# A two-layer hybrid decoder on one core: mixer and top-k reordered, weight chunks of half the rows and twice the columns

## The chip, the core and the metric

The kernel runs on one core of a Trainium2 chip. Five engines work side by side: TensorE (PE), VectorE (DVE), ScalarE (ACT), GpSimd (POOL) and SyncE (SP); 16 DMA engines move data between HBM and the on-chip memory. The metric is the device time of one execution in microseconds (us), lower is better.

## The reference

Two layers, each a mixer of four head groups and a product-key expert layer (PEER), over 256 tokens of width 1024, all in float32. The last lines are the part that moves the data: each token picks 8 x 16 experts of 16384, and each expert is a row of `exp_u` and a row of `exp_v`, 4 KB each.

```python
for l in range(DEPTH):                       # 2
    h = _rmsnorm(x, norm_mix[l])
    z = h @ w_in[l]                          # 1024 x 2464
    oa = differential attention(aq, ak, av)  # "diff"
    ob = latent attention(cq, ckv, kpe)      # "mla"
    oc = spatial gating(zc)                  # "sgu"
    od = dilated attention(dq, dk, dv)       # "dil"
    x = x + concat(norm(oa), norm(ob), norm(oc), norm(od)) @ w_out[l]
    x = x + _peer(_rmsnorm(x, norm_ffn[l]), peer_w_q[l], ...)
def _peer(h, w_q, sub_keys, exp_u, exp_v):
    s = (h @ w_q) . sub_keys                 # 8 heads x 2 halves x 128 keys
    sv, si = top_k(s, 16)
    top, pos = top_k(sv[0] + sv[1], 16)      # 16 x 16 candidates per head
    a = gelu(h . exp_u[eidx])                # 128 experts per token
    return sum(softmax(top) * a * exp_v[eidx])
```

## The kernel before

The 256 tokens are two tiles of 128 (t = 0, 1), so there are four (layer, tile) units. The program is a row of five steps. Step n computes the mixer and the top-k of unit n ("pre") and, interleaved, works off the picks of unit n-1 ("gat"); step 0 has no picks of an earlier unit, step 4 has nothing else. Step 0 also makes `z` of the second tile of layer 0 ("next z"), so step 1 has no `z` of its own. At the end of each step every engine waits for all others (`step_done`).

A pick is one expert per token. POOL gathers its 128 rows of `exp_u` and, two picks behind, of `exp_v` (`fetch_u`, `fetch_v`), 0.524 MB each, into 8 slots. DVE multiplies the `u` rows with the normalised input and sums (`dot_pick`), ACT makes gelu, weight and a diagonal matrix (`weigh_pick`), PE adds diagonal x `v` rows into PSUM (`sum_pick`, two matmuls of 512 columns). `u` of pick p+8 is fetched once the dot of pick p is done, `v` of pick p+8 once PE has summed pick p, and POOL issues `u` and `v` in one fixed order, so the later of the two conditions holds up both.

How many picks each engine works off between two pieces of the mixer is a table, `PACE_BY_POINT`: at a point DVE goes on to that count, ACT stays one behind, PE two. After the top-k of a unit its own first 20 picks (`AHEAD`) are worked off inside the same step, at the counts of `PACE_AHEAD`.

Weights come through a ring of 4 places (`ring`), in step 0 with 6 spare places in the slots of the picks (`rows_uv`), which are free there. A chunk is 1024 rows x 308 columns of `w_in` or x 256 columns of `w_out` and `w_q`; in memory one partition's piece of one row is contiguous, so a chunk is 1024 packets of 1232 or 1024 bytes. SP loads chunks when their place is free (`wait_used`), and at the end of a step the first four chunks of the next.

Order of the mixer: `z` 0 to 7, with the scores of diff after `z` 5; scores of dil; probabilities of diff turned (transposed) and weighed with the values ("pv"); mla turned and scored; dil turned and weighed; sgu; mla turned and weighed; norms; output projection (`proj`); norm and gain of the result (`h2`), turned; queries (`peerq`) and key scores (`keys`); top-k on DVE. In step 0 the next z pieces stand between these: 0 after the scores of dil, 1 after those of mla, 2 and 3 before the mixed result is turned, 4 after the projection, 5 to 7 after the first keys. Top-k runs in two halves of four heads. After each half's expert numbers (`experts_ready`) DVE waits for the exponentials of the gates from ACT (`gates_exped`) before it goes on. POOL starts to fetch a unit's picks when the first half is ready; in step 0 it also waits until the last `peerq` has used the spare places.

## Time and profile before

| | before |
|---|---|
| median of 3 runs | 1652.15 us (1650.92 to 1655.59) |
| the profiled execution's own time | 1653.65 us |
| its span, first to last instruction | 1651.8 us |
| PE / DVE / ACT / POOL busy | 81% / 58% / 38% / 59% |
| moved by DMA | 609.44 MB, mean 369 GB/s |
| of these the gathers | 536.94 MB, 147456 packets |

The profiled execution is one run of its own; its span leaves 1.85 us outside the first and last instruction. Busy shares are averages over five steps with different limits. The DMA share in the stage views is the mean busy share of the 16 DMA engines, and slightly over 1 where they are full.

### The profile page before, as it was taken

The page shows a single profiled execution, that of the slowest core. Times are in us where ns is not written, and L with a number is a line of the kernel's source. Part 1 is how long each engine was busy: PE and PEld are TensorE (multiplying, and loading weights), DVE is VectorE, ACT ScalarE, POOL GpSimd, SP SyncE. Part 2 cuts the span into 40 slices and gives each one's busy share as a digit, 9 for nine tenths or more (in the row PEclk, how much of TensorE's full clock was granted, in tenths as well). Part 3 has the DMA queues.
Part 4 walks back from the last instruction along what each step waited for, and adds up shares of the span by engine and source line. Part 5 has one row for each costly group of instructions (what it writes and reads, how often), then busy time and mean ns, then how long its engine had stood idle before and what let it go on. Part 6 is the DMA issues. An engine that isn't in the chain of part 4 may idle for free. (4 is left out here: it accounts for less than half of the span.)

```text
span 1651.8 us, 15427 instructions
## 1 busy us (share of the span) xinstructions
PE 1330.7 (81%) x4028; PEld 668.4 (40%) x4028; DVE 966.3 (58%) x2547; ACT 635.2 (38%) x2016; POOL 971.9 (59%) x1030
## 2 busy tenths in 40 slices
PE   5887778789977679988996779978998787777776
PEld 4666223355632235444552235535563332222222
DVE  1527855745594955456576684564559695444444
ACT  2521334544343343445333343444434343333332
POOL 0001777647666666556666567554756777777772
PEclk9999899889999899989999899998999899999999
DMA  9152999979999999999999999998999999999996
GB/s 333 57 191 76 399 409 409 388 293 392 404 397 407 409 383 397 400 407 369 402 402 402 409 381 395 398 407 316 393 405 398 399 409 411 409 409 409 409 409 265
DMA packets 209926, 609.44 MB, mean 369 GB/s; under 512 B 18352, under 2 KB 76976, under 8 KB 209840
## 3 DMA queue, kind: packets, MB, share of 16 engines
q0 software_dynamic: 147456, 536.94, 82.3%
q1 hardware_dynamic: 60112, 69.14, 12.1%
q10 hardware_dynamic: 2272, 2.39, 0.5%
q8 instruction: 34, 0.56, 0.1%
q14 instruction: 52, 0.43, 0.1%
...
## 5 line engine op out<-in xcount | busy, mean ns | idle before, releaser
L721 PE MATMUL pe_sum<-rows_uv,diag 128*128 128x512 f32 x2048 | 990.7, 624 | 255.3 <-DMA rows_uv<-in_experts_v,expert 141.2
L970 DVE SCALAR_TENSOR_TENSOR rows_uv<-rows_uv,h_bank 128x1024 f32<-128x1024 f32 x512 | 607.9, 1219 | 277.3 <-DMA rows_uv<-in_experts_u,expert 260.1
L1310 POOL DMA_INDIRECT rows_uv<-in_experts_u,expert x512 | 483.6, 945 | 417.5 <-DVE expert L1289 158.4
L721 PEld LDWEIGHTS pe_sum<-rows_uv,diag 128*128 128x128 f32 x2048 | 377.3, 196 | 820.9 <-issue 604.8
L1321 POOL DMA_INDIRECT rows_uv<-in_experts_v,expert x512 | 487.8, 953 | 234.4 <-issue 124.9
L496 ACT ACTIVATE gelus<-dots 128x1 f32<-128x1 f32 x512 | 102.1, 199 | 570.8 <-DVE rows_uv L970 567.6
L507 ACT ACTIVATE diag<-id_sb,weights 128x128 f32<-128x128 f32 x512 | 205.6, 402 | 27.9 <-PE pe_sum L721 11.7
L501 ACT ACTIVATE weights<-gelus,gate 128x1 f32<-128x1 f32 x512 | 150.7, 294 | 16.6
L833 PE MATMUL s_bank<-ring,hT 128*128 128x308 f32 x320 | 88.8, 433 | 1.6 <-ACT hT L554 1.6
L833 PEld LDWEIGHTS s_bank<-ring,hT 128*128 128x128 f32 x320 | 62.5, 196 | 30.6 <-issue 11.5
L595 ACT ACTIVATE z<-s_bank 128x308 f32<-128x308 f32 x24 | 10.2, 424 | 115.1 <-PE s_bank L833 115.1
L932 PEld LDWEIGHTS s_bank<-hT,ring 128*128 128x128 f32 x448 | 51.1, 192 | 3.9 <-issue 2.9
L932 PE MATMUL s_bank<-hT,ring 128*128 128x128 f32 x448 | 51.3, 275 | 0.8 <-ACT hT L677 0.8
L1227 DVE MAX8 rot<-z 128x8 f32<-128x128 f32 x128 | 27.7, 279 | 38.2 <-ACT z L686 38.0
L915 PE MATMUL v_bank<-ring,hT 128*128 128x256 f32 x224 | 49.5, 379 | 0.0
L1207 DVE TENSOR_TENSOR x<-x,v_bank 128x512 f32<-128x512 f32 x8 | 5.5, 688 | 73.8 <-PE v_bank L915 73.8
L1102 DVE SCALAR_TENSOR_TENSOR scores<-v_bank,mask_sb 128x512 f32<-128x512 f32 (+1 forms) x30 | 17.5, 585 | 52.3 <-PE v_bank L805 51.9
L915 PEld LDWEIGHTS v_bank<-ring,hT 128*128 128x128 f32 x224 | 42.6, 190 | 8.3 <-issue 2.9
L970 DVE DVE_READ_ACCUMULATOR rows_uv<-rows_uv,h_bank 128x1 f32 x512 | 42.0, 82 | 0.0
L1063 DVE TENSOR_TENSOR rot<-z,rope_sb 128x64 f32<-128x64 f32 (+1 forms) x12 | 2.5, 207 | 61.4 <-ACT z L595 61.3
L1044 DVE TENSOR_SCALAR ms<-sumsq 128x1 f32<-128x1 f32 (+2 forms) x27 | 4.4, 163 | 54.7 <-ACT scores L542 31.0
L1229 DVE FIND_INDEX8 top_i<-rot,z 128x8 uint32<-128x128 f32 x128 | 34.1, 285 | 0.0
...
## 6 DMA issues: line engine op xcount, KB each, us to landing
...
rows_uv<-in_experts_u,expert POOLq DMA_INDIRECT x512, 10.8
rows_uv<-in_experts_v,expert POOLq DMA_INDIRECT x512, 10.9
...
rows_uv<-in_w_out SPq DMA_DIRECT2D x2, 1024.0 KB, 13.4
...
```

Of the source, the lines that this page charges most:

```text
L496: A.activation(gelus[:, p:p + 1], dots[:, p:p + 1], ACT.Gelu_apprx_tanh).then_inc(dot_gelud, 1)
L501: A.activation(weights[:, p:p + 1], gelus[:, p:p + 1], ACT.Copy, scale=gate[:, tile % T, h, k:k + 1]).then_inc(weight_made, 1)
L507: A.activation(diag[:, i % DIAGS, :], id_sb[:, :], ACT.Copy, scale=weights[:, p:p + 1]).then_inc(diag_made, 1)
L721: last = nc.tensor.matmul(pe_sum[c][:, :], diag[:, i % DIAGS, :], rows_uv[:, 1, p % SLOTS, c * CH:(c + 1) * CH], start=(p == PE_SLOTS[0]), ...
L833: last = nc.tensor.matmul(bank[:, 0:WC], left[:, k, :], chunk[:, k, :], start=(k == 0), stop=(k == KC - 1))
L915: last = nc.tensor.matmul(bank[:, half * HALF:(half + 1) * HALF], hT[:, k, :], chunk[:, k, :], start=(k == 0), stop=(k == KC - 1))
L932: last = nc.tensor.matmul(bank[:, i * P:(i + 1) * P], chunk[:, k, i % 2 * P:(i % 2 + 1) * P], hT[:, k, :], start=(k == 0), stop=(k == KC - 1))
L970: V.scalar_tensor_tensor(rows_uv[:, 0, b, :], rows_uv[:, 0, b, :], 1.0, h2_bank[:, :], ALU.mult, ALU.mult, accum_out=dots[:, p:p + 1]).the ...
L1227: ins = V.max(vals[:, part], src)
L1229: ins = V.max_index(numbers[:, part], vals[:, part], src)
L1310: G.indirect_dma_start(rows_uv[:, 0, b, :], None, experts_u, bass.IndirectOffsetOnAxis(ap=expert[:, tile % T, p:p + 1], axis=0)).then_inc( ...
L1321: G.indirect_dma_start(rows_uv[:, 1, b, :], None, experts_v, bass.IndirectOffsetOnAxis(ap=expert[:, tile % T, p:p + 1], axis=0)).then_inc( ...
```

## The change

Nothing of what is computed changes; two multiplications are applied elsewhere.

- Chunks: 512 rows x 616 columns of `w_in`, x 512 columns of `w_out` and `w_q`. Bytes are the same, packets are 2464 and 2048 bytes and half as many. Two `z` pieces now need the same two chunks, and the places of both come free after the second. The projection writes 512 columns per matmul instead of 256.
- Norms: PE turns `x` itself; the factor of the norm is applied where ACT empties the `z` banks. The same is done for `h2` (gain in DVE right after the projection, the norm's factor where ACT empties the key scores).
- Mixer order: `z` 6, then mla turned and scored, `z` 7, scores of dil, and then the three groups turned and weighed in a row: diff, mla (with sgu behind it), dil.
- Next z in step 0: 0 and 1 before the mixed result is turned, 4 after the projection, 5 to 7 after the first keys, 2 and 3 after the last keys. The chunks of `w_q` for the last `peerq` lie in the ring, so POOL waits in step 0 for next z 7 alone. The first chunks of step 1 (`w_out`) are loaded after the last `peerq` and next z 3.
- Top-k: four parts of two heads (`PARTS`) instead of two of four. `AHEAD` is 28 instead of 20, and the pace tables are new: 30 counts lie between the points z5 and mixT (57 to 87), 37 before (42 to 79).

```diff
-    HALF = CH // 2
+    KH = KC // 2
...
-    AHEAD = 20
+    AHEAD = 28
...
+    PARTS = 4
+    PART = PICKS // PARTS
+    PACE_AHEAD = {(1, "top"): 1, (1, "pairs"): 4, (1, "onehot"): 7, (2, "top"): 10, (2, "pairs"): 13, (2, "onehot"): 16,
+                  (3, "top"): 19, (3, "pairs"): 22, (3, "onehot"): 25}
...
-        jobs = [("cT",)] + of("diff") + of("dil") + [("pv", "diff")] + of("mla")
-        jobs += [("pv", "dil"), ("sgu",), ("pv", "mla"), ("proj", 0), ("proj", 1)]
+        jobs = [("cT",)] + of("diff") + of("mla") + of("dil")
+        jobs += [("pv", "diff"), ("pv", "mla"), ("sgu",), ("pv", "dil"), ("proj", 0), ("proj", 1)]
...
-        jobs += [("qkT", "dil")] + more(0) + turn("diff")
-        jobs += [("mlaT", 0), ("mlaT", 1)] + more(1) + turn("dil") + turn("mla") + more(2, 3)
+        jobs += [("qkT", "dil")] + turn("diff") + turn("mla") + turn("dil") + more(0, 1)
...
-                return w[layer:layer + 1].rearrange("o (k p) n -> p (o k) n", p=P)[:, :, first:first + n]
+                return w[layer:layer + 1].rearrange("o (k p) n -> p (o k) n", p=P)[:, c % 2 * KH:c % 2 * KH + KH, first:first + n]
             if c < NW:
-                return cols(w_in, c * WC, WC)
-            c -= NW
-            return cols(w_out if c < 4 else w_q, c % 4 * HALF, HALF)
+                return cols(w_in, c // 2 * 2 * WC, 2 * WC)
+            return cols(w_out if c < NW + 4 else w_q, (c - NW) % 4 // 2 * CH, CH)
...
-            n = WC if c < NW else HALF
+            n = 2 * WC if c < NW else CH
+            return places[place][:, 0:KH * n].rearrange("p (k n) -> p k n", k=KH)
...
-                        sp.wait_ge(mix_done, 1)
+                        sp.wait_ge(mix_done, 2)
...
-                            wait_used(sp, NW + 2 + place if both else NW + 4 + place)
+                            wait_used(sp, (NW + 6, NW + 7, 2, 3)[place] if both else NW + 4 + place)
...
-                        act.wait_ge(rstd_ready, power_at("mix_in") + 1)
-                        own.go(A.activation(wide[:, t, :], x[:, t, :], ACT.Copy, scale=rstd[:, 0:1]), h_ready)
...
+                                if c == 0:
+                                    act.wait_ge(rstd_ready, power_at("mix_in") + 1)
+                                own.go(A.activation(z[:, c * WC:(c + 1) * WC], take("z", c)[:, 0:WC], ACT.Copy, scale=rstd[:, 0:1]), s_emptied)
...
-                        if j == 0:
-                            empty_next(*range(5, NW))
+                            if j == c == 0:
+                                act.wait_ge(rstd_ready, power_at("ffn") + 1)
+                            own.go(A.activation(by_half[:, 4 * j:4 * j + 4, c, :], bank[:, :].rearrange("p (h n) -> p h n", h=4), ACT.Copy,
+                                                scale=rstd[:, 11:12]), s_emptied)
+                        empty_next(*((5, 6, 7) if j == 0 else (2, 3)))
...
-                    weigh_until(this, PACE_AHEAD["pairs1"] - ACT_LAG)
-                    exp_gates(1)
+                    for part in range(1, PARTS):
+                        weigh_until(this, PACE_AHEAD[part, "pairs"] - ACT_LAG)
+                        exp_gates(part)
...
-                            for k in range(KC):
-                                last = nc.tensor.matmul(bank[:, half * HALF:(half + 1) * HALF], hT[:, k, :], chunk[:, k, :],
-                                                        start=(k == 0), stop=(k == KC - 1))
+                            for k in range(KH):
+                                last = nc.tensor.matmul(bank[:, :], hT[:, half * KH + k, :], chunk[:, k, :],
+                                                        start=(half == k == 0), stop=(half == 1 and k == KH - 1))
...
+                        next_z(*((5, 6, 7) if j == 0 else (2, 3)))
...
+                        own.link(V.tensor_tensor(wide[:, t, cols], x[:, t, cols], ffn_gain[:, cols], ALU.mult), h2_ready)
...
-                    for part in range(2):
+                    for part in range(PARTS):
...
+                        top16([(top_v[:, i, :], top_i[:, i, :], key_scores[:, i, :]) for i in range(2 * h0, 2 * h0 + 2 * ph)])
+                        between("top")
...
+                            if pre and tile == this and p % PART == 0:
+                                pool.wait_ge(experts_ready, p // PART + 1)
...
-                        pool.wait_ge(s_filled, S_AT["peerq", 1] + 1)
-                    pool.wait_ge(experts_ready, 1)
+
+                        pool.wait_ge(s_filled, S_AT["next z", NW - 1] + 1)
```

ACT in step 0, from the first `peerq` to the exponentials of the gates; before:

```order
L682 ACTIVATE scores<-s_bank 128x512 [waits s_filled_0]
L686 ACTIVATE z<-s_bank 128x4x128 [waits s_filled_0] x2
L603 ACTIVATE z<-s_bank 128x308 [waits s_filled_0] x3
L682 ACTIVATE scores<-s_bank 128x512 [waits s_filled_0]
L686 ACTIVATE z<-s_bank 128x4x128 [waits s_filled_0] x2
L694 ACTIVATE gate<-gate 128x64 [waits shifted_0]
```

and now:

```order
L686 ACTIVATE scores<-s_bank 128x512 [waits s_filled_0]
L692 ACTIVATE z<-s_bank,rstd 128x4x128 [waits rstd_ready_0,s_filled_0]
L692 ACTIVATE z<-s_bank,rstd 128x4x128 [waits s_filled_0]
L606 ACTIVATE z<-s_bank,rstd 128x308 [waits s_filled_0] x3
L686 ACTIVATE scores<-s_bank 128x512 [waits s_filled_0]
L692 ACTIVATE z<-s_bank,rstd 128x4x128 [waits s_filled_0] x2
L606 ACTIVATE z<-s_bank,rstd 128x308 [waits s_filled_0] x2
L700 ACTIVATE gate<-gate 128x32 [waits shifted_0]
L709 ACTIVATE h_bank<-wide,rstd 128x512 x2
```

The exponentials of part 0 (`gate<-gate`) stood behind the last key scores and now stand behind the emptying of next z 2 and 3 as well (the last `z` row, x2).

PE in step 1, from the scores of mla or dil on (`pe_sum` rows are picks, two matmuls each; `scores` rows turn probabilities; `values` rows weigh them); before:

```order
L721 MATMUL pe_sum<-rows_uv,diag 128x512 x4
L767 MATMUL s_bank<-id_sb,mq 96x128 x4
L767 MATMUL s_bank<-id_sb,mk 96x128 x4
L721 MATMUL pe_sum<-rows_uv,diag 128x512 x2
L805 MATMUL v_bank<-kT_mla,qT_mla 128x256 x4
L721 MATMUL pe_sum<-rows_uv,diag 128x512 x2
L767 MATMUL s_bank<-id_sb,scores 128x128 x8
L826 MATMUL v_bank<-values_dil,z 128x64 x8
L721 MATMUL pe_sum<-rows_uv,diag 128x512 x4
L897 MATMUL v_bank<-z,sgu_sb 128x64 x4
L721 MATMUL pe_sum<-rows_uv,diag 128x512 x4
L767 MATMUL s_bank<-id_sb,scores 128x128 x8
```

and now:

```order
L774 MATMUL s_bank<-id_sb,z 128x128 x4
L728 MATMUL pe_sum<-rows_uv,diag 128x512 x4
L812 MATMUL v_bank<-kT_dil,qT_dil 128x256 x4
L728 MATMUL pe_sum<-rows_uv,diag 128x512 x4
L774 MATMUL s_bank<-id_sb,scores 128x128 x8
L833 MATMUL v_bank<-values_diff,z 128x64 x8
L728 MATMUL pe_sum<-rows_uv,diag 128x512 x4
L774 MATMUL s_bank<-id_sb,scores 128x128 x8
L833 MATMUL v_bank<-values_mla,z 128x64 x8
L900 MATMUL v_bank<-z,sgu_sb 128x64 x4
L728 MATMUL pe_sum<-rows_uv,diag 128x512 x4
L774 MATMUL s_bank<-id_sb,scores 128x128 x8
```

The scores of mla moved ahead of the first turning, sgu (`sgu_sb`) follows the weighing of mla at once, and between the last scores and the last weighing there are 6 picks.

PE at the end of step 0, from the projection on; before:

```order
L915 MATMUL v_bank<-rows_uv,hT 128x256 x16
L915 MATMUL v_bank<-ring,hT 128x256 x16
L833 MATMUL s_bank<-rows_uv,wide 128x308 x8
L767 MATMUL s_bank<-id_sb,wide 128x128 x8
L932 MATMUL s_bank<-hT,ring 128x128 x32
L941 MATMUL s_bank<-keys_sb,scores 128x128 x8
L833 MATMUL s_bank<-rows_uv,wide 128x308 x24
L932 MATMUL s_bank<-hT,rows_uv 128x128 x32
L941 MATMUL s_bank<-keys_sb,scores 128x128 x8
```

and now:

```order
L774 MATMUL s_bank<-id_sb,wide 128x128 x8
L918 MATMUL v_bank<-rows_uv,hT 128x512 x8
L918 MATMUL v_bank<-ring,hT 128x512 x8
L843 MATMUL s_bank<-rows_uv,wide 128x308 x8
L774 MATMUL s_bank<-id_sb,wide 128x128 x8
L934 MATMUL s_bank<-hT,rows_uv 128x128 x32
L943 MATMUL s_bank<-keys_sb,scores 128x128 x8
L843 MATMUL s_bank<-rows_uv,wide 128x308 x24
L934 MATMUL s_bank<-hT,ring 128x128 x32
L943 MATMUL s_bank<-keys_sb,scores 128x128 x8
L843 MATMUL s_bank<-ring,wide 128x308 x16
```

The last row but two of before, next z 5 to 7, keeps its place; next z 2 and 3 (`ring,wide`) now close the step.

## Rows read from the trace of the kernel before

**Rows 1.** Windows view, five stages: length, busy us by engine, granted clock, DMA share, GB/s.

```profile
0.00:160.00 160.00, 124.41 (x613) 96.68 (x613) 62.07 (x272) 47.33 (x131) 0.94 (x7) 0.97 0.49 163
160.00:525.00 365.00, 290.15 (x865) 139.75 (x865) 233.19 (x603) 147.94 (x472) 245.68 (x259) 0.94 0.99 385
525.00:905.00 380.00, 318.22 (x975) 162.77 (x973) 232.09 (x625) 152.94 (x491) 236.56 (x250) 0.96 1.02 397
905.00:1300.00 395.00, 338.82 (x1048) 176.68 (x1049) 246.24 (x640) 164.22 (x523) 246.38 (x260) 0.96 1.00 389
1300.00:1636.00 336.00, 253.56 (x519) 90.36 (x517) 187.24 (x393) 120.67 (x394) 242.34 (x257) 0.97 1.03 409
```

**Rows 2.** Windows view, the stretches in which the DMA engines ran short after the first gather.

```profile
160.00:170.00 10.00, 0.00 (x0) 0.00 (x1) 7.89 (x36) 1.85 (x7) 7.56 (x9) 0.50 0.76 252
...
350.00:380.00 30.00, 24.92 (x84) 14.84 (x85) 13.97 (x31) 15.84 (x55) 15.00 (x17) 0.83 0.68 227
590.00:600.00 10.00, 5.83 (x12) 2.02 (x10) 3.24 (x10) 1.92 (x6) 4.64 (x6) 0.94 0.84 301
750.00:770.00 20.00, 19.22 (x58) 9.54 (x58) 12.55 (x31) 10.26 (x39) 12.87 (x14) 0.96 0.92 323
980.00:1000.00 20.00, 18.37 (x52) 8.78 (x51) 12.51 (x30) 9.21 (x29) 12.21 (x14) 0.99 0.91 338
1130.00:1160.00 30.00, 24.25 (x95) 15.40 (x94) 17.52 (x33) 14.84 (x46) 13.90 (x16) 0.89 0.77 263
```

**Rows 3.** Timeline view of PE in step 0: start, duration, instruction, idle time before it.

```profile
18.54 19.81 PE L833 MATMUL s_bank<-ring,hT 128*128 128x308 f32 x64 [1.56 <-ACT hT L554]
...
67.47 6.82 PE L833 MATMUL s_bank<-ring,wide 128*128 128x308 f32 x16
...
97.21 1.25 PE L767 MATMUL s_bank<-id_sb,wide 128*128 128x128 f32 x8
...
132.33 12.68 PE L833 MATMUL s_bank<-rows_uv,wide 128*128 128x308 f32 x48 [0.18 <-issue]
144.84 7.31 PE L932 MATMUL s_bank<-hT,rows_uv 128*128 128x128 f32 x64
152.93 1.68 PE L941 MATMUL s_bank<-keys_sb,scores 64*128 64x128 f32 x16 [0.78 <-ACT scores L682]
```

**Rows 4.** Timeline view of DVE around the first top-k.

```profile
132.89 0.87 DVE L1227 MAX8 rot<-z 128x8 f32<-128x128 f32 x4 [12.51 <-ACT z L686]
...
149.10 0.23 DVE L1264 TENSOR_TENSOR gate<-mk 128x64 f32<-128x64 f32 x1
...
150.62 1.23 DVE L1280 TENSOR_TENSOR scores<-iota,mq 128x1024 f32<-128x1024 f32 x1
...
158.42 0.25 DVE L1289 TENSOR_SCALAR expert<-mq,lay 128x64 uint32<-128x64 f32 x1
...
164.29 1.22 DVE L970 SCALAR_TENSOR_TENSOR rows_uv<-rows_uv,h_bank 128x1024 f32<-128x1024 f32 x1
```

**Rows 5.** Timeline view of SP's queue at the end of step 0.

```profile
114.42 16.30 SPq L475 DMA_DIRECT2D ring<-in_w_out  x4
```

**Rows 6.** Timeline view of DVE in the mixer of step 1.

```profile
272.34 1.22 DVE L970 SCALAR_TENSOR_TENSOR rows_uv<-rows_uv,h_bank 128x1024 f32<-128x1024 f32 x1 [1.33 <-DMA rows_uv<-in_experts_u,expert]
...
358.01 0.42 DVE L1134 TENSOR_TENSOR wide<-v_bank,rden_dil 128x256 f32<-128x256 f32 x1 [5.57 <-PE v_bank L826]
364.69 1.24 DVE L1185 SCALAR_TENSOR_TENSOR wide<-v_bank,col,z 128x64 f32<-128x64 f32 x4 [6.26 <-PE v_bank L897]
365.97 1.22 DVE L970 SCALAR_TENSOR_TENSOR rows_uv<-rows_uv,h_bank 128x1024 f32<-128x1024 f32 x1
```

**Rows 7.** DMA view, 630 to 670 us: queue, packets, MB, share of 16 engines.

```profile
q0 software_dynamic: 3264, 11.88, 75.6%
q1 hardware_dynamic: 3264, 3.96, 27.7%
```

**Rows 8.** Page part 5: the dot of one pick.

```profile
L970 DVE SCALAR_TENSOR_TENSOR rows_uv<-rows_uv,h_bank 128x1024 f32<-128x1024 f32 x512 | 607.9, 1219 | 277.3 <-DMA rows_uv<-in_experts_u,expert 260.1
```

More of the change, by code:

```diff
@@ L629, in scalar_program @@
                     exps("diff")
-                    if both:
-                        act.wait_ge(next_rstd, 1)
-                        own.go(A.activation(wide[:, 1, :], x[:, 1, :], ACT.Copy, scale=rstd[:, NEXT:NEXT + 1]), next_h)
+                    empty_z_until(7 * WC)
+                    at("mlaT")
+                    for j, dst in enumerate((qT["mla"][0:MQ, :, :], kT["mla"][0:MQ, :, q_at])):
+                        bank = take("mlaT", j)[0:MQ, :].rearrange("p (b q) -> p b q", b=4)
+                        own.go(A.activation(dst, bank, ACT.Copy), s_emptied)
+                    at("mla")
+                    exps("mla")
                     empty_z_until(IN_W)
+                    own.go(A.activation(values["dil"][:, t, :], z[:, Z_DV:Z_DV + GROUP], ACT.Copy), values_ready)
                     if both:
@@ L639, in scalar_program @@
                                                 scale=col[:, C_MIX + k:C_MIX + k + 1]), s_emptied if k % 4 == 3 else scalar_step)
-                    own.go(A.activation(values["dil"][:, t, :], z[:, Z_DV:Z_DV + GROUP], ACT.Copy), values_ready)
                     queries_keys("dil")
@@ L846, in tensor_program @@
                         if not z_kept:
[L847 to L850 removed]
+                            z_chunk_of("z", c, "hT", hT)
                         if c == 4:
```

252 lines of the change are left out of this document (117 added, 135 removed).

## The prediction, made before the changed kernel ran

> **What bounds the kernel now.** I read the windows view by steps first [rows 1], its last two numbers: before 160 us the 16 DMA engines are half empty (163 GB/s), afterwards they carry 385, 397, 389 and, where only picks are left, 409 GB/s. The reader is to see that no engine is the limit after 160 us; the gathers are. One pick is 2 x 0.524 MB, 2.56 us at 409 GB/s. So the time is the moment of the first gather (159 us, behind the expert numbers at 158.42 [rows 4]), plus the bytes after it, plus the time in which the DMA engines ran short, plus a tail of some 15 us that the change leaves alone. What ran short, against 410 GB/s: 365 x 25/410 = 22.3, 380 x 13/410 = 12.0 and 395 x 21/410 = 20.2 us in the three steps, 55 us together. I then looked at shorter windows for where that is [rows 2]: 3.9 us at the start, 13.4 at 350, 2.7 at 590, 4.2 at 750, 3.5 at 980 and 10.8 at 1130; 38.5 us. The other 16 are small losses, most of them where weights and gathers share the engines (397 GB/s).
>
> The gaps at 350, 750 and 1130 (28.4 us) all lie in the mixer. From the dot at 272.34 to the one at 365.97 DVE did 26 picks in 93.6 us, where the DMA engines need 66.6: 27 us late, with eight slots of cover. Just ahead of the second dot it waited 5.57 us for the weighed values of dil and 6.26 us for sgu [rows 6].
>
> **Step 0.** PE has the same work as before, in another order. It starts some 2 us earlier than 18.54 [rows 3]: it need not wait for the norm, though z 0 now needs two chunks. It had few holes, ended its keys at 152.93 + 1.68 = 154.6, and I expect its end between 155 and 158, since the same holes in the mixer remain (and with them a slower piece: 6.82 us for the first next z, where 48 matmuls took 12.68, 4.2 for each 16). Counted back from 156: next z 2 and 3 8.4, keys 1.7 and a wait 0.8, peerq 7.3, next z 5 to 7 12.7 [rows 3], so the first keys are there at 125 instead of 132.2. DVE needed 25.5 us from its first MAX8 to the expert numbers of a half [rows 4]. A quarter halves all but the 1.5 us of small index steps between 149.10 and 150.62 (and a few like them): 14.3 us. First expert numbers at 140, first gather at 141; POOL's other condition, next z 7, is met at 138. That is **18 us earlier**.
>
> Two things take most of it back. The four `w_out` chunks of step 1 were issued from 114.42 to 130.7 [rows 5], ahead of the gathers, while the DMA engines idled; now they wait for the last peerq and next z 3, 148 us and later, and fall among the gathers: 4.19 MB, **+10.2**. And the gate exponentials: DVE reaches `gates_exped` at 140, but ACT first empties next z 2 and 3, at 156. DVE, and behind it all further top-k parts and every dot, stands for 16 us; the first dot comes at 156.5 plus a quarter's first top-k (4.9), 161.5 to 164.5, where it was 164.29 [rows 4]. The gathers run on without dots until the slots are full: 14 transfers and the four chunks are 11.5 MB, 28 us, so the engines are fed until 169. Then DVE has three parts and 28 dots: 3 x 14.3 + 28 x 1.22 [rows 8] = 77 us, the gathers 28 x 2.56 = 72. I take **+3** for slots that fill late, with 0 (the chunks cover it) and +8 (DVE's 16 us less half its cover) as bounds. Step 0 in sum: -18 + 10.2 + 3 = **-5**, bounds -10 and +3.
>
> **Packets.** From 630 to 670 us each queue sent 3264 packets, one for one [rows 7]. A gather packet averages 3640 bytes and 0.756 x 40 x 16 / 3264 = 148 ns of an engine, a weight packet 1213 bytes and 54.3 ns. That is 0.0387 ns a byte and 7.3 ns a packet. After 160 us 36 chunks of 1024 packets are loaded; half as many packets are 18432 fewer, x 7.3 / 16 = 8.4 us. I take **-8**, bounds 0 and -12 (all the small losses but four). It lies on the path, because there the DMA engines are full.
>
> The Trainium skill speaks against this term: DMA: Bandwidth & Descriptors, section Specifications, has 512 bytes as the smallest transfer for line rate, and 1232 is above it. By that rule the term would be 0 and the sum 8 us higher; the trace disagrees so far, since the fit of the two packet kinds leaves 7.3 ns.
>
> With one packet of each in turn, a chunk of 2464-byte packets also takes 40% of the bandwidth instead of 25% (2464 of 6104 bytes, 1213 of 4853), so a pair of chunks lands in some 16 us. Two z pieces and 8 picks take 26 us; the pairs are there in time, and I cost the coarser ring at nothing. If it failed, PE would stand up to 10 us per pair, of which the slots cover all.
>
> **The mixer in steps 1 to 3.** I followed the new order by hand for step 1, with the durations of before. From count 57 to 86 are 29 picks, 74 us of gathers. DVE has 29 dots (34 us), some 31 us of its own mixer work, and waits for PE seven times, about 30 us: 3 for the scores of diff, 2.5 of mla, 7 of dil (PE sums picks 71 to 73 first), 6.5 for pv diff (PE waits there for a diagonal that ACT makes only behind the exponentials of dil), 5 each for pv mla and pv dil, 1 for sgu. Sum 96 us, 22 late, where before was 27. The waits move, the 6.26 for sgu goes, and 5 us are gained. The gap of 13.4 shrinks by that, that of step 3 (same lengths) too, and that of step 2 (tile 0, half the keys) by 2: **-12**. Bounds: -25 (lateness under the cover of the slots, the three gaps all but gone) and +8 (2 to 3 us more in each, as the pick just behind the exponentials of dil already costs 4).
>
> **Ends of the steps.** At 590 and 980 POOL has fetched all that it may and waits for the barrier [rows 2]. Now the last DVE piece before it is the end of a part and three dots, about 1.5 us more. Three such barriers count: **+4**, bounds 0 and +8. **Top-k behind step 3's mixer.** Where no weights are loaded beside it (unit 3), 77 us of DVE stand against 72 us of gathers, and three picks come only every 8 us: by hand up to 18 us late where 11 were covered. **+5**, bounds 0 and +8. In the other steps 5 MB of `w_in` (12 us) cover it. The shorter norm chains gain nothing, since the picks go on beside them. The 512-column matmuls write the same columns: nothing.
>
> **The sum.** 1653.65 - 5 - 8 - 12 + 4 + 5 = 1637.6 for the profiled execution. It was 1.5 us above the median of 1652.15, so 1636 for the median.
>
> **Rivals.** (a) The mixer's waits only change place, as lateness of 26 or 27 remains: no -12, **1648**. For it: I followed the order for one step only, and five of the seven waits remain. Against: sgu. (b) The lateness falls under the cover: -25 in place of -12 and a little from the barriers, **1620**. For it: three scorings now lie ahead of all turning. (c) DVE becomes the bound of every top-k: it waits for ACT's exponentials four times per unit instead of twice, each with a change of ACT's table, and 28 dots stand between. If a part takes 16.5 us instead of 14.3 and each dot group starts behind a wait, a unit's stretch is 85 us and not 77, so 13 over the 72. Four times 5 beyond what covers it, on a mixer that gains nothing, is 1648 + 20 = **1668**. It decides from 80 us per stretch on. For it: 77 us are already over the 72. Against: 12 us of weights cover two of the four. (d) Larger packets bring nothing: **1644**. By the page's rule above it would be so; the trace's fit speaks against it.
>
> **How the numbers follow.** The sum 0.41, (a) 0.17, (b) 0.16, (c) 0.17, (d) 0.09. A measurement of this kernel tells some 0.3% from no change, 1647 to 1657. Faster: most of the sum (0.34), all of (b), half of (d) and a third of (a): 0.61. Same: 0.04 of the sum, half of (a), the rest of (d): 0.18. Slower: 0.21, which is (c) and the upper ends of the others. The range takes in (b) with its own spread and reaches halfway to (c): 1614 to 1660.
>
> **What would show it.** First gather at 138 to 144 and first dot at 161 to 165, with DVE idle 16 us ahead of `gate_sum`. Weight packets near 100 ns and 402 GB/s or more where they share the engines. Gaps in the mixers of steps 1 and 3 of 5 to 9 us, with DVE waiting longest for pv diff. A second look at the stretches behind 940 and 1330 tells (c) from the sum. It would be wrong if PE in step 0 ended past 160, or if z pieces waited for chunks.

## The result and the profile after

The changed kernel takes 1682.4 us (median of 4 runs, 1680.8 to 1683.3), against 1651.5 us of the kernel before in the same comparison: ratio 1.019, 95% interval 1.016 to 1.022. It is slower by some 31 us where I had forecast 1636, and above the range of 1614 to 1660.

The windows view of the same stretches as in [rows 1], now of the changed kernel. The columns are the stretch, busy time and instructions of PE, its weight loads, DVE, ACT and POOL, PE's granted clock, the share of the DMA engines, and GB/s:

```profile
0.00:160.00 160.00, 127.66 (x564) 93.30 (x565) 50.05 (x220) 43.34 (x123) 8.76 (x15) 0.91 0.43 155
160.00:525.00 365.00, 295.50 (x848) 138.57 (x847) 240.23 (x653) 157.84 (x484) 232.02 (x247) 0.93 0.99 386
525.00:905.00 380.00, 313.93 (x930) 154.59 (x931) 236.42 (x664) 152.03 (x480) 231.60 (x247) 0.94 1.01 393
905.00:1300.00 395.00, 326.33 (x952) 161.16 (x951) 241.17 (x658) 161.39 (x500) 238.94 (x254) 0.94 0.98 378
1300.00:1636.00 336.00, 256.17 (x556) 96.45 (x555) 206.19 (x498) 131.41 (x412) 242.04 (x257) 0.97 1.01 394
```

The last number of a row is to be read first: 155, 386, 393, 378 and 394 GB/s, where 163, 385, 397, 389 and 409 stood. The most telling is the last, since in that stretch no weights are loaded and no mixer runs: only the top-k of unit 3 and picks.

To see where the time goes I took the stretches of 10 us in which less than 385 GB/s flowed and turned each into time lost against 410 GB/s, as in the prediction. A few of the changed kernel:

```profile
390.00:400.00 10.00, 8.44 (x48) 5.90 (x46) 2.88 (x6) 5.05 (x16) 4.77 (x6) 0.93 0.60 175
570.00:580.00 10.00, 6.12 (x8) 2.56 (x9) 9.72 (x39) 2.76 (x10) 5.38 (x6) 0.66 0.85 287
960.00:970.00 10.00, 4.03 (x5) 1.85 (x6) 9.81 (x46) 2.70 (x9) 4.91 (x6) 0.74 0.83 296
1180.00:1190.00 10.00, 7.74 (x30) 5.04 (x31) 0.98 (x3) 4.96 (x15) 3.62 (x4) 0.67 0.76 253
1360.00:1370.00 10.00, 6.39 (x11) 2.83 (x12) 9.72 (x38) 2.99 (x11) 5.63 (x6) 0.66 0.88 312
```

Two kinds are told apart by DVE's column. At 390 and 1180 (mixers of steps 1 and 3) DVE is busy for 2.9 and 1.0 of 10 us: it waits for others. At 570, 960 and 1360 (top-k of units 1, 2 and 3) it is busy for 9.7 or 9.8: it is the bound. Summed up over each profiled execution, in us:

| | before | after | difference |
|---|---|---|---|
| up to 170 us | 13.9 | 3.0 | -10.9 |
| w_out chunks of step 1 among the gathers | no | yes | +10.2 |
| mixers (step 1, 2, 3) | 15.6, 4.2, 10.7 | 14.9, 5.9, 18.4 | +8.7 |
| top-k (units 0 to 3) | 0, 2.7, 3.5, 2.4 | 4.2, 7.1, 7.7, 15.0 | +25.4 |
| all stretches over 385 GB/s | 11.6 | 7.6 | -4.0 |

The sum is +29.4; the spans differ by 1680.7 - 1651.8 = 28.9. So the shortfalls account for the time, and the top-k is the largest item. The 10.2 is a price, not a reading: 4.19 MB at 410 GB/s. The ends of steps at 590 and 980, [rows 2], are counted with the top-k; they cost 2.7 and 3.5 us before, and the ends of the same steps in the changed kernel, at 620 and 1020, 0.7 and 1.0. Of the 15.0 in unit 3, 6.3 lie at 1280 to 1320, around its first quarter, beside which the last picks of unit 2 are worked off. There e1, e6, e7 and e9 below lose 5.4 to 7.0 as well and e3, which has the quarters, nothing. So these do not come from the quarters; which change brings them is not shown.

**Step 0.** The rows of PE that answer to [rows 3] (start, length, line, what is written from what):

```profile
88.69 9.66 PE L843 MATMUL s_bank<-ring,wide 128*128 128x308 f32 x32
98.19 0.60 PE L774 MATMUL s_bank<-id_sb,wide 128*128 128x128 f32 x4
...
131.30 1.68 PE L943 MATMUL s_bank<-keys_sb,scores 64*128 64x128 f32 x16 [0.78 <-ACT scores L686]
133.41 12.68 PE L843 MATMUL s_bank<-rows_uv,wide 128*128 128x308 f32 x48 [0.43 <-ACT z L692]
145.93 7.31 PE L934 MATMUL s_bank<-hT,ring 128*128 128x128 f32 x64
...
156.11 8.53 PE L843 MATMUL s_bank<-ring,wide 128*128 128x308 f32 x32 [0.42 <-ACT z L692]
```

The mixed values are turned at 98.19, before at 97.21, although next z 2 and 3 (8.5 us) are no longer ahead of them. They now end PE's step at 164.6, where I expected 155 to 158. And DVE, against [rows 4]:

```profile
133.84 0.87 DVE L1232 MAX8 rot<-z 128x8 f32<-128x128 f32 x4 [12.23 <-ACT z L692]
...
148.16 0.24 DVE L1292 TENSOR_SCALAR expert<-mq,lay 128x32 uint32<-128x32 f32 x1
165.42 0.19 DVE L1295 TENSOR_REDUCE gate_sum<-gate 128x2 f32<-128x32 f32 x1 [17.02 <-ACT gate L700]
...
170.93 1.22 DVE L971 SCALAR_TENSOR_TENSOR rows_uv<-rows_uv,h_bank 128x1024 f32<-128x1024 f32 x1
```

The first quarter takes 14.3 us from its first MAX8 to the step that makes the expert numbers (133.84 to 148.16), as forecast; what is late is its start, since PE ends the first keys at 133 and not at 125. The expert numbers are there at 148.4, the first gather starts at 149.3 (forecast 138 to 144). Then DVE stands 17.02 us for ACT's exponentials; I had said 16. The first dot is at 170.93 instead of 161.5 to 164.5.

**A quarter of top-k.** The expert numbers of the third and fourth quarter of unit 3, and the first of the dots between:

```profile
1381.40 0.24 DVE L1292 TENSOR_SCALAR expert<-mq,lay 128x32 uint32<-128x32 f32 x1
...
1382.32 0.87 DVE L1232 MAX8 rot<-z 128x8 f32<-128x128 f32 x4
...
1387.18 1.22 DVE L971 SCALAR_TENSOR_TENSOR rows_uv<-rows_uv,h_bank 128x1024 f32<-128x1024 f32 x1
...
1407.26 0.24 DVE L1292 TENSOR_SCALAR expert<-mq,lay 128x32 uint32<-128x32 f32 x1
```

From one quarter's numbers to the next are 25.86 us. Nine dots are 9 x 1.146 = 10.3 of them (a dot starts 1.146 us behind the one before), so a quarter is 15.5 us of DVE, where I had 14.3. Of the difference 0.9 us stand ahead of the next MAX8 (1381.40 to 1382.32: the expert numbers themselves and the sums of the gates), which 14.3, counted from MAX8 to the numbers, left out. DVE waits for nothing in this stretch, for ACT's exponentials neither. Nine picks are 23.0 us of gathers: DVE loses 2.8 us per quarter.

**The mixer of step 1.** The waits view of DVE, which names the waiting line, what it waited for, us in total, times and the longest. First before, 272 to 366 us, the stretch of the 26 picks of the prediction:

```profile
DVE scores L1102 <- PE v_bank L805: 15.7, 5, 6.3
DVE wide L1185 <- PE v_bank L897: 6.3, 1, 6.3
DVE wide L1134 <- PE v_bank L826: 5.6, 1, 5.6
...
DVE wide L1132 <- PE v_bank L826: 4.8, 1, 4.8
DVE cT L1079 <- PE v_bank L767: 2.5, 1, 2.5
```

The same 26 picks in the changed kernel, 317 to 411 us:

```profile
DVE scores L1103 <- PE v_bank L812: 18.9, 5, 10.0
DVE wide L1133 <- PE v_bank L833: 9.1, 1, 9.1
DVE wide L1135 <- PE v_bank L833: 7.5, 2, 4.3
DVE cT L1080 <- PE v_bank L774: 2.5, 1, 2.5
...
DVE wide L1187 <- PE v_bank L900: 0.5, 1, 0.5
```

Before, these waits are 15.7 + 6.3 + 5.6 + 4.8 + 2.5 = 34.9 us; after, 38.5. The 26 picks take 92.1 us (dots at 318.58 and 410.69) where they took 93.6. The one for sgu went from 6.3 to 0.5 as forecast, and the others grew by more: the scores from 15.7 to 18.9 (the longest, dil, 10.0 instead of the 7 that I had), the weighed values of diff from 4.8 to 9.1 (I had 6.5).

### The profile page after: what moved, and what is told of

Same layout as the page of the kernel before. It is cut to its first block and busy times, and to the rows that moved or that the text cites. A ratio compares the mean times of both kernels' runs of the same rounds, so it can differ in the third digit from the quotient of the medians.

```text
span 1680.7 us, 15456 instructions
## 1 busy us (share of the span) xinstructions
PE 1347.1 (80%) x3900; PEld 653.7 (39%) x3900; DVE 993.5 (59%) x2731; ACT 657.9 (39%) x2036; POOL 965.6 (57%) x1030
## 3 DMA queue, kind: packets, MB, share of 16 engines
q1 hardware_dynamic: 31440, 69.14, 10.9%
## 5 line engine op out<-in xcount | busy, mean ns | idle before, releaser
L728 PE MATMUL pe_sum<-rows_uv,diag 128*128 128x512 f32 x2048 | 1002.5, 632 | 277.0 <-ACT diag L511 188.1
L1313 POOL DMA_INDIRECT rows_uv<-in_experts_u,expert x512 | 482.8, 943 | 449.8 <-DVE rows_uv L971 161.5
L728 PEld LDWEIGHTS pe_sum<-rows_uv,diag 128*128 128x128 f32 x2048 | 384.5, 199 | 852.0 <-issue 550.3
L1324 POOL DMA_INDIRECT rows_uv<-in_experts_v,expert x512 | 482.2, 942 | 237.1 <-issue 122.5
L511 ACT ACTIVATE diag<-id_sb,weights 128x128 f32<-128x128 f32 x512 | 205.6, 402 | 25.5 <-PE pe_sum L728 8.9
L843 PE MATMUL s_bank<-ring,hT 128*128 128x308 f32 x320 | 88.7, 433 | 10.2 <-DMA ring<-in_w_in 10.2
L843 PEld LDWEIGHTS s_bank<-ring,hT 128*128 128x128 f32 x320 | 62.4, 196 | 39.2 <-issue 20.2
L598 ACT ACTIVATE z<-s_bank,rstd 128x308 f32<-128x308 f32 x24 | 12.4, 517 | 150.1 <-PE s_bank L843 150.1
L1210 DVE TENSOR_TENSOR x<-x,v_bank 128x512 f32<-128x512 f32 x8 | 5.5, 688 | 85.9 <-PE v_bank L918 85.9
L918 PE MATMUL v_bank<-ring,hT 128*128 128x512 f32 x112 | 49.2, 592 | 0.0
L686 ACT ACTIVATE scores<-s_bank 128x512 f32<-128x512 f32 x8 | 4.8, 597 | 79.6 <-PE s_bank L934 79.6
## 6 DMA issues: line engine op xcount, KB each, us to landing
ring<-in_w_in SPq DMA_DIRECT2D x20, 1232.0 KB, 13.9
```

The source lines that it names most:

```text
L511: A.activation(diag[:, i % DIAGS, :], id_sb[:, :], ACT.Copy, scale=weights[:, p:p + 1]).then_inc(diag_made, 1)
L728: last = nc.tensor.matmul(pe_sum[c][:, :], diag[:, i % DIAGS, :], rows_uv[:, 1, p % SLOTS, c * CH:(c + 1) * CH], start=(p == PE_SLOTS[0]), ...
L843: last = nc.tensor.matmul(bank[:, 0:WC], left[:, k, :], chunks[k // KH][:, k % KH, c % 2 * WC:c % 2 * WC + WC], start=(k == 0), stop=(k == ...
L918: last = nc.tensor.matmul(bank[:, :], hT[:, half * KH + k, :], chunk[:, k, :], start=(half == k == 0), stop=(half == 1 and k == KH - 1))
L1313: G.indirect_dma_start(rows_uv[:, 0, b, :], None, experts_u, bass.IndirectOffsetOnAxis(ap=expert[:, tile % T, p:p + 1], axis=0)).then_inc( ...
L1324: G.indirect_dma_start(rows_uv[:, 1, b, :], None, experts_v, bass.IndirectOffsetOnAxis(ap=expert[:, tile % T, p:p + 1], axis=0)).then_inc( ...
```

## The experiments

All times are medians in us, ratios are against the kernel before of the same comparison (its median was 1651.5 to 1654.3), with 95% intervals. Beside them what a profiled execution of each shows: when the first gather starts, and the shortfalls of the mixers, of the top-k and of the stretches over 385 GB/s (small), read as in the table above:

| kernel | us | ratio | first gather | mixers | top-k | small |
|---|---|---|---|---|---|---|
| before | 1651.5 | | 159.6 | 30.5 | 8.6 | 11.6 |
| changed | 1682.4 | 1.019 (1.016 to 1.022) | 149.3 | 39.2 | 34.0 | 7.6 |
| e1 changed, top-k in two parts | 1659.8 | 1.003 (1.002 to 1.005) | 158.8 | 37.8 | 11.1 | 5.3 |
| e2 before, new chunks | 1649.5 | 0.998 (0.996 to 1.000) | 159.6 | 32.8 | 6.9 | 5.8 |
| e3 before, quarters | 1667.4 | 1.008 (1.006 to 1.010) | 153.1 | 32.3 | 25.8 | 14.2 |
| e4 changed, z 7 earlier | 1677.5 | 1.015 (1.012 to 1.017) | 145.3 | 37.6 | 34.5 | 6.2 |
| e5 changed, early exponentials | 1679.4 | 1.017 (1.014 to 1.020) | 147.4 | 41.9 | 30.5 | 6.8 |
| e6 e1, step 0 as before | 1663.6 | 1.007 (1.005 to 1.010) | 166.6 | 39.2 | 8.0 | 7.5 |
| e7 changed, 38 picks | 1658.8 | 1.004 (1.002 to 1.005) | 147.5 | 46.5 | 7.0 | 6.7 |
| e8 e2, unit 0 in quarters | 1642.6 | 0.994 (0.992 to 0.997) | 152.1 | 42.5 | 5.3 | 6.9 |
| e9 e6, next z in the mixer | 1655.3 | 1.002 (1.000 to 1.003) | 160.9 | 41.3 | 10.7 | 5.5 |
| e10 e8, more picks in mixers | 1639.2 | 0.992 (0.990 to 0.994) | 151.6 | 27.5 | 10.4 | 6.6 |
| e11 e8, sgu first | 1640.7 | 0.993 (0.991 to 0.995) | 149.8 | 34.4 | 8.1 | 5.1 |
| e12 e8, both | 1639.7 | 0.992 (0.989 to 0.994) | 150.0 | 33.0 | 7.5 | 5.7 |

The mixers' column is one execution each and scatters: e2, e3 and e8 have the same mixer in steps 1 to 3 and read 32.8, 32.3 and 42.5. Differences below 10 there are no evidence by themselves. The top-k column is steadier: kernels with halves and 20 picks behind unit 0 read 5 to 11, with quarters and 28 picks 26 to 35.

### e1: the top-k back in two parts

```diff
-    AHEAD = 28
+    AHEAD = 20
...
-    PARTS = 4
+    PARTS = 2
-    PACE_AHEAD = {(1, "top"): 1, (1, "pairs"): 4, (1, "onehot"): 7, ...}
+    PACE_AHEAD = {"top0": 5, "top1": 8, "pairs0": 10, "pairs1": 12, "onehot": 15}
```

> The changed kernel with its top-k in two parts again, as before (first 20 picks beside it instead of 28, the dots between at the old places; the eight picks go to other points); order of the mixer, chunks and step 0 stay changed. Theory A (quarters make DVE the bound of each top-k: 36 us of DMA shortfall lie there after the change, 9 before): -27, and the first gather some 10 us later since a half takes 25 us to its numbers and not 14.3: 1663 to 1668, top-k stretches at 400 GB/s or more. Theory B (the new mixer order is what costs): no gain from this, 1678 to 1692.

1659.8 us, 22.5 below the changed kernel, and the top-k shortfalls are 11.1 instead of 34.0. Theory A holds: quarters with their 28 picks cost most of the loss. The median is even below A's band. I had charged 10 us for the later first gather (158.8 against 149.3), and only 4.9 of them are lost up to 170 us: in both kernels SP issues two `w_out` chunks at 153.3, which e1 loads while it waits for its gathers.

### e2: the new chunks alone

```diff
-                return w[...][:, :, first:first + n]
+                return w[...][:, c % 2 * KH:c % 2 * KH + KH, first:first + n]
-                return cols(w_in, c * WC, WC)
+                return cols(w_in, c // 2 * 2 * WC, 2 * WC)
```

> The kernel before, with the weight chunks of half the rows and twice the columns and nothing else. Theory A (a packet has a fixed price of 7.3 ns of an engine): 4 to 8 us faster, 1643 to 1648, weight packets near 100 ns each. Theory B (the cost goes by bytes alone): 1650 to 1653. A loss would say that pairs of chunks come late and PE waits for them.

The DMA view of this kernel from 625 to 665 us answers to [rows 7]:

```profile
q0 software_dynamic: 3077, 11.21, 70.2%
q1 hardware_dynamic: 2083, 4.98, 32.4%
```

A weight packet has 2391 bytes and takes 0.324 x 640 / 2083 = 99.5 ns, a gather packet 3643 bytes and 146 ns. I had forecast 100 ns. A line through these two leaves 10.7 ns for a packet of no bytes (7.3 before), but it joins two kinds of packet; the line through the two weight packets (1213 bytes 54.3 ns, 2391 bytes 99.5 ns) leaves 7.8. Stretches over 385 GB/s lose 5.8 us instead of 11.6. Of that 3.8 us of time are left (0.9977 x 1652): a gain, but at the edge of what is resolved (the interval ends at 0.9998), and half of my 8. The median, 1649.5, lies in neither theory's band but between them. The smallest packet for line rate of the Trainium skill (DMA: Bandwidth & Descriptors, section Specifications: 512 bytes) would make it nothing; the 99.5 ns and the 5.8 us speak against that for packets of 1232 bytes, the time of the whole kernel is close to either.

### e3: the quarters alone

```diff
-    AHEAD = 20
+    AHEAD = 28
...
+    PARTS = 4
...
-                    for part in range(2):
+                    for part in range(PARTS):
```

> The kernel before, with top-k in four parts (28 picks beside it) and nothing else. Theory A (quarters are the cost): +27 in the top-k stretches of the four units, -7 from an earlier first gather (behind the last peerq, near 152): 1668 to 1675. Theory B (mixer order is the cost): -7 to 0, 1644 to 1652.

0.8% above the kernel before, some 13 us, and just below A's band: the top-k column rises by 17 and not by 27, the first gather is 6.5 earlier, as said. The pace tables change with the parts here as well. So the quarters with 28 picks are slower in either surrounding, and more so in the changed kernel. Theory B falls.

### e4: z 7 ahead of the scores of mla

In step 3 the waits view of the changed kernel from 1090 to 1215 us (of e4 below from 1080 to 1215, as its step 3 starts earlier) has a row that step 1 doesn't have, since there `z` was made in step 0:

```profile
DVE scores L1103 <- PE v_bank L812: 18.6, 5, 9.4
DVE rot L1064 <- ACT z L598: 11.4, 1, 11.4
```

PE reaches z 7 only behind the turning and scoring of mla, and stands 4.8 us for a diagonal on the way. I had followed step 1 and taken step 3 for the same.

```diff
-    BETWEEN = {4: [("qkT", "diff")], 5: [("mq",), ("mkv",)], 6: [("mlaT", 0), ("mlaT", 1)]}
+    BETWEEN = {4: [("qkT", "diff")], 5: [("mq",), ("mkv",)], 7: [("mlaT", 0), ("mlaT", 1)]}
-                        elif c == 6:
+                        elif c == 7:
                             at("mlaT")
```

> The changed kernel with the last piece of z computed ahead of the turning and scoring of mla instead of behind. Theory A (in step 3 DVE waits 11.4 us for that piece because PE stands 4.8 us for a diagonal ahead of it): that wait goes and the shortfall of step 3's mixer (19 us) shrinks by 6 to 8, step 2's by 1 or 2; step 1, where z is kept, is unchanged: 1673 to 1677. Theory B (the waits of the mixer only change place): 1680 to 1684, the scores of mla waited for longer instead.

The time fell by 4.9 (the intervals just overlap), as theory A said, but not for its reason. The same rows of this kernel:

```profile
DVE scores L1102 <- PE v_bank L811: 16.0, 5, 7.9
DVE rot L1063 <- ACT z L598: 12.2, 1, 12.2
```

The wait for z stays, 12.2 us, although PE makes the piece 11.0 us behind z 6 instead of 25.4: the edit moves it forward in DVE's order too, ahead of the scores of mla, so DVE comes to it as much earlier. The mixer of step 3 loses 18.5 instead of 18.4. So theory B holds for the mixer, though not in its words: the scores are waited for less, 16.0 instead of 18.6, and not more. The first gather is at 145.3 instead of 149.3, so the gain, if it is one, lies in step 0, which neither theory named.

### e5: the first exponentials early

```diff
                         empty_next(*((5, 6, 7) if j == 0 else (2, 3)))
+                        if both and j == 0:
+                            exp_gates(0)
+                            copy_h2()
```

> The changed kernel, in step 0 alone with ACT's exponentials of the first quarter (and its copy of h2) ahead of emptying the last keys and next z 2 and 3, so that the 17 us for which DVE stood there go; first dot near 155 instead of 170.9. Theory A (that wait is what made the slots late: shortfalls at 220 and 250 of 4 us): 1677 to 1679. Theory B (the w_out chunks and the eight slots covered it; behind it DVE's parts set the rate): 1681 to 1684.

The edit also moves ACT's copies of h2 (`copy_h2`). The first dot comes at 152.2 instead of 170.9, the first gather at 147.4 instead of 149.3, and the shortfalls at 220 and 250, the 4.2 of theory A, are gone. The time is 3.0 us less, just outside A's band, but the intervals of the two kernels overlap, so the time by itself settles nothing. A wait of 17 us cost some 4 by the shortfalls and 3 by the time: most of it was covered, where the prediction had eight slots and four chunks as the cover and 3 us as the rest.

### e6 and e9: what two pieces do in the mixer's holes

e6 is e1 with next z 2 and 3, the loads and POOL's start in step 0 as before. Next z 0 and 1, which stood in the mixer before, stay behind it, and the pace table is e1's, so e6 differs from e2 in more than the mixer's order:

```diff
-                    next_z(0, 1)
+                    next_z(0, 1, 2, 3)
                     at("mixT")
...
-                        next_z(*((5, 6, 7) if j == 0 else (2, 3)))
+                        next_z(*((5, 6, 7) if j == 0 else ()))
```

> The kernel of e1 (changed mixer and chunks, top-k in two parts) with step 0's order of before: next z 2 and 3 ahead of the mixed values' turning, the w_out chunks of step 1 loaded ahead of the gathers. It differs from e2 in the mixer's order (with the norm steps moved) alone. Theory A (these pieces fit in holes that the new mixer has too): first gather at 159 to 161, w_out no longer among the gathers, 1651 to 1654. Theory B (the new order has no such holes): first gather at 165 to 168, 1656 to 1661. Either way the rest against e2's 1649 is what the mixer's order costs, where I had forecast a gain of 12.

Theory B, without doubt: the first gather is at 166.6, 7 us later than in e2. The time, 1663.6, is above even B's band. PE's timeline:

```profile
88.25 17.86 PE L839 MATMUL s_bank<-ring,wide 128*128 128x308 f32 x64
105.96 0.60 PE L770 MATMUL s_bank<-id_sb,wide 128*128 128x128 f32 x4
```

Four pieces now stand in a row from 88.25 to 106, and only then are the mixed values turned. So I took them apart, as in the kernel before, leaving the new order of the scorings:

```diff
                     score("dil")
+                    next_z(0)
                     turn_and_weigh("diff")
+                    next_z(1)
                     turn_and_weigh("mla")
...
-                    next_z(0, 1, 2, 3)
+                    next_z(2, 3)
```

> The kernel of e6 (1663.6, first gather 166.6) with next z 0 and 1 not behind the mixer but in it, one behind the scores of dil and one behind the weighing of diff, as the kernel before has them; only step 0 has these pieces. Theory A (in the mixer of step 0 PE waits anyway, so two pieces there cost nothing, and behind it the hole holds only two more): the turning of the mixed values starts at 97 to 99 instead of 106, first gather at 158 to 161, 1655 to 1658. PE stays at a granted clock of 0.9 or more between 60 and 100. Theory B (the chain of DVE and ACT through the new mixer is longer by itself): first gather later than 163, 1660 or more.

```profile
74.32 5.78 PE L841 MATMUL s_bank<-ring,wide 128*128 128x308 f32 x16
...
82.22 4.37 PE L841 MATMUL s_bank<-ring,wide 128*128 128x308 f32 x16
...
91.86 8.51 PE L841 MATMUL s_bank<-ring,wide 128*128 128x308 f32 x32
100.21 0.60 PE L772 MATMUL s_bank<-id_sb,wide 128*128 128x128 f32 x4
```

The turning starts at 100.2 instead of 106, the first gather at 160.9 instead of 166.6, the time is 1655.3 instead of 1663.6. Two pieces in the mixer took 10.2 us of PE and moved the end of the weighing by 3.6 (the last piece starts at 91.86 instead of 88.25). Time and first gather are in theory A's bands, the turning is 1.2 us later than A had it, and the granted clock is not at 0.9 from 60 us on (0.74 to 80 us, see the last section). The mixer of step 0 has holes for PE, and a piece there costs little. Behind the mixer there is one more hole, and it is short: in the changed kernel PE starts its two pieces there at 88.69, DVE has the mixed values at 94.57, and PE turns them only at 98.19. So the hole is 5.9 us, less than two pieces. The changed kernel had emptied the holes in the mixer and overfilled this one.

### e7: 38 picks beside the top-k

```diff
-    AHEAD = 28
+    AHEAD = 38
...
-    PACE_AHEAD = {(1, "top"): 1, (1, "pairs"): 4, (1, "onehot"): 7, ...}
+    PACE_AHEAD = {(1, "top"): 2, (1, "pairs"): 6, (1, "onehot"): 10, ...}
```

> The changed kernel with 38 picks instead of 28 beside each top-k, four at each point (ten fewer at z0 to z3 and proj). Theory A (a quarter takes DVE 15.6 us, with 9 dots 26 us where the gathers take 23; with 12 dots 29.4 against 30.7, so the DMA engines are the slower again): the top-k shortfalls go from 27 us to 8 to 12, 1662 to 1668. Theory B (the loss lies in four waits per unit for ACT, or at the barriers, whatever the dots): 1678 to 1684.

1658.8, 23.6 less and below A's band, with the quarters and all their waits for ACT in place. The top-k of unit 3, first with 28 picks (changed kernel), then with 38:

```profile
1322.00:1420.00 98.00, 70.60 (x143) 28.14 (x142) 85.57 (x292) 39.96 (x112) 65.15 (x70) 0.90 0.98 372
```

```profile
1310.00:1420.00 110.00, 84.95 (x177) 34.37 (x175) 95.61 (x309) 48.66 (x140) 81.45 (x87) 0.91 1.03 409
```

DVE is as busy in both, 0.87 of the time, but 409 GB/s flow instead of 372. What counts is how many dots stand beside a quarter: 12 x 2.56 = 30.7 us of gathers against 15.5 + 12 x 1.146 = 29.3 of DVE. Theory A holds and B falls: neither the waits for ACT nor the barriers are the cause. The top-k shortfall that is left (7.0) lies at 1270 to 1300, beside the first quarter of unit 3; units 1 and 2 have none. The mixers lose the most of all here (46.5), as they have fewer picks.

### e8: quarters for unit 0 only, with the early exponentials

```diff
+    def parts(tile):
+        return 4 if tile == 0 else 2
...
+                            if both:
+                                exp_gates(0)
+                                copy_h2()
...
-                    for part in range(2):
+                    for part in range(parts(this)):
```

> The kernel of e2 (before with the new chunks alone), with top-k in quarters in step 0 only, and there the first exponentials early; mixer and all other top-ks as before. Theory A (quarters gain where no gathers run yet, and lose where they do): first gather near 152 instead of 159.6, against e2's 1649 some 6 us less, 1641 to 1645. Theory B (the picks of step 0 then fall short behind DVE's parts): 1648 to 1652.

1642.6, 6.9 below e2 (the intervals just overlap) and 0.6% below the kernel before. Where nothing is gathered yet, smaller parts start the gathers 7.5 us earlier, and the top-k column does not rise (5.3 against 6.9). What the early exponentials alone give here was not measured.

### e10, e11 and e12: the mixer's waits and its picks

e10 moves four picks into the mixer; e11 takes the wait for sgu away; both start from e8.

```diff
-        ("mla", 1), ("dilT", 1), ("pv dil", 2), ("mlaT", 2), ..., ("mixed", 4), ..., ("proj0", 3), ("proj1", 5), ...
+        ("mla", 2), ("dilT", 2), ("pv dil", 3), ("mlaT", 3), ..., ("mixed", 3), ..., ("proj0", 2), ("proj1", 3), ...
```

> The kernel of e8 (1642.6) with four picks more in the mixer (at the turnings and weighings of dil and mla) and four fewer at mixed, proj0 and proj1. Theory A (the mixer's shortfall is its length less its picks x 2.56 us; four more picks take 1.15 us of DVE each, in waits that are there anyway): the shortfalls near 350 and 1130 shrink by 3 to 8 us each, 1632 to 1640. Theory B (each pick makes the mixer longer by PE's 1.9 us of sums and DVE's 1.15, and proj then falls short): 1641 to 1648.

```diff
                     turn_and_weigh("dil")
-                    at("pv dil")
                     bank = fill("v", "sgu")
                     ...
+                    at("pv dil")
```

> The kernel of e8 with the sgu matmuls right behind the weighing of dil on PE, ahead of the sums of picks that stood between; the one wait of DVE (6.2 us) that I had counted as gone in the changed kernel, taken away alone. Theory A (a wait that goes makes the mixer shorter): the shortfalls of the three mixers shrink by 3 to 5 us each, 1630 to 1638. Theory B (the waits only change place: those sums are then waited for behind it): 1640 to 1645, with the 6.2 us spread over the weighing of mla and the mixed values.

DVE's waits in the mixer of step 1 in e8 (L1159 weighed values of dil and mla, L1210 sgu, L1157 diff), then in e11:

```profile
DVE wide L1159 <- PE v_bank L852: 6.7, 2, 5.6
DVE wide L1210 <- PE v_bank L923: 6.2, 1, 6.2
DVE wide L1157 <- PE v_bank L852: 4.8, 1, 4.8
```

```profile
DVE wide L1159 <- PE v_bank L852: 11.6, 2, 6.0
...
DVE wide L1157 <- PE v_bank L852: 4.6, 1, 4.6
...
DVE wide L1210 <- PE v_bank L922: 1.3, 1, 1.3
```

The wait for sgu fell from 6.2 to 1.3, and that for the weighed values of dil and mla rose from 6.7 to 11.6: 4.9 each. PE's sums are still made ahead of what DVE needs next. So the wait changes place, as theory B said; the 2 us by which the kernel is faster than e8 are within both intervals. e10 gained 3.4 us (intervals overlap too) and has the smallest mixer column, 27.5 instead of 42.5, and 5 us more behind it (the top-k column). That four more picks in the mixer are worth their place is likely but not settled.

> The kernel of e8 with the edits of e10 (four picks more in the mixer) and of e11 (sgu ahead of the picks) together, as the version that should stand best. Theory A (a mixer's time goes with its picks against its length, and both edits only shift waits inside it): what e10 gave and little more, 1635 to 1640, ratio to before 0.989 to 0.993. Theory B (the sgu edit gives 2 us of its own): 1634 to 1637.

e12 adds nothing to e10: 1639.7. It is 0.8% faster than the kernel before (0.989 to 0.994); e10, e11 and e12 do not differ beyond their intervals. All three have the new chunks, the quarters and early exponentials for unit 0 and, but for sgu in e11 and e12, the mixer's order of before.

## Why the prediction was wrong

By the ratios, the way from the kernel before to the changed one is: chunks -4 (e2), the mixer's order with its norms and pace table +6 (e9 against e2), next z 0 and 1 out of the mixer +9 (e6 against e9), the rest of step 0's order -7 (e1 against e6), quarters everywhere +26 (changed against e1); the sum is 31, and by the intervals each difference is uncertain by 4 to 6. The forecast had -8 for the chunks, -12 for the mixer, -5 for step 0 and +9 for top-k and the ends of the steps. The parts do not match one for one: its -5 held the earlier gathers that the quarters give unit 0, which here are inside the +26.

- **Top-k: the step that failed by most.** I wrote +5 for unit 3 and +4 for the barriers, and let 5 MB of `w_in` cover units 1 and 2. Of DVE's time I had little wrong: 15.5 us for a quarter, not 14.3, but 1.146 for a dot, not 1.22, so 3 x 15.5 + 28 x 1.146 = 78.6 us for a unit where I had 77. What failed is the cover. The shortfalls are 7.1, 7.7 and 15.0 us in units 1 to 3, and the 2.8 us per quarter, 8.4 for three, came through in full (8.7 behind 1340): the 11 us of cover that I had set against them took nothing away. The weights in units 1 and 2 did not either, since they are not there: SP issues them for step 2 at 479 and 507, and from 545 to 610, beside the last three quarters of unit 1, the gathers' queue alone moves 23.50 MB and the weights' queue nothing; from 935 to 1015, in unit 2, it is the same. Why the slots covered nothing is not shown. The +4 for the ends of the steps did not come (0.7 and 1.0 at 620 and 1020). Rival (c) was this mechanism, but the point from which I let it decide, 80 us, was too high, and its waits for ACT were not the cause: e7 keeps them all. The number of dots beside a quarter decides.
- **The mixer: -12 failed, and by e9 against e2 in sign (+6, uncertain by 4).** The sum of waits in step 1 is 38.5 us where 34.9 was, and the lateness is as before, 92.1 - 66.6 = 25.5 us against 27. The mechanism of rival (a), waits that change place, is what e11 and e4 show. My hand count had 12.5 us for the scores of all three groups, which took 18.9 (3 of the difference at dil), and was short by 2.6 at pv diff. Step 3 I had taken for "same lengths" and not followed, though `z` is made in it: 11.4 us for z 7 there, and 18.4 us of shortfall where 10.7 were.
- **Step 0: -5, by the right terms but for one.** DVE stood 17 us for the exponentials (I had 16), which cost 4.2 us of shortfall (+3), and the `w_out` chunks were issued at 153 and 165, among the gathers, as said. The count back from PE's end of 156 failed: I let "the same holes in the mixer remain", while the very pieces that I moved had filled them. e6 and e9 show what these are worth, 5.7 us at the first gather and some 9 us of time for two pieces. The end was 164.6, the first gather 149.3 instead of 141, so that 10 us were won there and not 18.
- **Packets: right in kind, half in size.** 99.5 ns as forecast; -3.8 instead of -8, as the small losses shrank by 5.8 only and the mixer of step 3 took some back in e2 (14.0 for 10.7, within the scatter).
- **Coarser ring at nothing:** in steps 1 to 3 no piece of z waited for a chunk. In the head z 0 waited 10.2 us for its two, and PE's first four pieces ended no later than before (36.6, where 38.4 was).

## What to carry to other kernels

Splitting a piece of work helped here where nothing ran beside it yet (e8). Where it shares an engine with a stream, compare per part: the part's own time plus the stream items beside it against what these items take on the other side (here 15.5 + 1.146 n against 2.56 n, equal at 11), and do not count on buffers to cover what is short: here all 8.4 us of three parts came through. Before moving a piece off the path, look whether it filled a hole: its time is then not won where it leaves, and most of it is paid where it goes (here 5.7 us later for two pieces of over 4 us each). And a wait that is taken away on one engine counts, as e11 suggests, only if the engine it waited for has less to do before the next thing that is needed.

## What the runs showed of the chip

The same matmuls ran slower in the emptied mixer of step 0. Before, and then in the changed kernel, from 60 to 80 and 80 to 100 us:

```profile
60.00:80.00 20.00, 15.70 (x76) 11.53 (x75) 9.34 (x38) 7.20 (x24) 0.00 (x0) 0.83 0.17 53
80.00:100.00 20.00, 16.96 (x86) 12.69 (x84) 7.07 (x27) 9.08 (x35) 0.00 (x0) 1.00 0.48 152
```

```profile
60.00:80.00 20.00, 13.77 (x57) 10.54 (x58) 8.25 (x32) 8.14 (x31) 0.00 (x0) 0.68 0.00 0
80.00:100.00 20.00, 17.93 (x73) 14.03 (x72) 6.80 (x27) 6.25 (x23) 0.00 (x0) 0.72 0.11 29
```

The granted clock is 0.68 and 0.72 instead of 0.83 and 1.00. Eight weighing matmuls (L833, 128 x 64, 1.94 us in the changed kernel at 81.72) took 1.08 in the kernel before at 84.68. So PE ran for a part of that time at the lower of its two levels, 1.2 GHz, behind stretches in which it stood. In e9, with the pieces back between the scorings, it is

```profile
60.00:80.00 20.00, 16.61 (x63) 11.96 (x62) 8.43 (x32) 7.84 (x30) 0.00 (x0) 0.74 0.00 1
80.00:100.00 20.00, 17.72 (x93) 13.80 (x92) 6.80 (x27) 6.07 (x20) 0.00 (x0) 1.00 0.37 131
```

and the same eight matmuls take 1.08 us again. So the two pieces make the difference in the second stretch; the lower clock in the first is there with them too (0.74) and has another cause, which stays open. Part of what a piece costs in a hole was thus given back by the matmuls behind it: the three weighings alone are 3 x 0.86 = 2.6 us shorter. In some of the top-k stretches the granted clock is low as well (0.66 at 570 and 1360), but there DVE is the bound.
